# Expert rows weighed by four 64x64 products on the quarters of TensorE

### What does this kernel compute?

```python
q = (x @ w_query).astype(f32).reshape(B, T, H, 2, PEER_QUERY_DIM // 2)
...
experts = jnp.take_along_axis(cand_e, top_pos, axis=-1)
g = jax.nn.softmax(top_s, axis=-1)
...
u = expert_down[e].astype(f32)
hdn = jax.nn.gelu(jnp.einsum('chkd,cd->chk', u, xt.astype(f32)))
return jnp.einsum('chk,chkd->cd', gt * hdn, expert_up[e].astype(f32))
...
h = h + peer_ffn(rms_norm(h, norm2_g[layer]), ...)
return rms_norm(h, norm_f_g)
```

### What does the change do?

The 128x128 diagonal matrix of a slot becomes a 128x64 one, `pairs` (ones where the partition modulo 64 equals the column) scaled by the coefficient. Each slot is four products of 64 partitions by 64 columns of weights and 512 columns of data. Quarter (r, c) takes the tokens of half r and the features of half c, and adds into bank r, partitions of half c. So a bank holds 64 tokens, with features 0 to 511 on its lower partitions and 512 to 1023 on its upper ones. `h` is put into the banks first, by four products with quarters of the identity. VectorE no longer adds rows in the last step: TensorE weighs all 16. The sums of squares of the last norm come from ScalarE's squares of the banks; a product with `pairs` adds the two halves of a token's features, VectorE adds the small constant, GpSimd takes the power -0.5. The output is stored in eight blocks of 64x512.

```diff
-                for half in range(2):
-                    last = mm(banks[expert_bank(s, half)][:, :], diag[:, k, :], up_row(n, cols[half]), start, half in stop)
-                last.then_inc(up_used, 1)
...
+QUARTERS = ((0, 0), (1, 1), (0, 1), (1, 0))
...
+        sides = [slice(0, HD), slice(HD, P)]
...
+            def weigh_quarters(t, k, row, stop=False):
+
+                for r, c in QUARTERS:
+                    last = mm(expert_bank(t, r)[sides[c], :], diag[sides[r], k, sides[c]], row[sides[r], cols[c]], False, stop)
+                return last
+
+            def begin_with_h(t):
+
+                for r, c in QUARTERS:
+                    mm(expert_bank(t, r)[sides[c], :], ident[sides[r], sides[r]], xs[sides[r], t, cols[c]], True, False)
...
+            def sum_squares(t):
+
+                pe.wait_ge(ssq3, 2 * t + 2)
+                mm(banks[6][:, 2 * t:2 * t + 2], pairs, stat[:, SQUARES[t]:SQUARES[t] + 2]).then_inc(sum_mm, 1)
...
@@ in weigh_turn, the loops over steps
                 pe.wait_ge(up_in[k % RING], (2 * s + k // RING + 1) * 16)
-                for half in range(2):
-                    last = mm(banks[2 * t + half][:, :], diag[:, k, :], ring_up[:, k % RING, cols[half]], False, False)
-                last.then_inc(up_used, 1)
+                pe.nop(nofuse=True)
+                weigh_quarters(t, k, ring_up[:, k % RING, :]).then_inc(up_used, 1)
...
@@ TensorE, the last step
-            for nth, k in enumerate(WEIGHED):
-                weigh(k, LAST, stop=(1,) if k == WEIGHED[-1] else (), nth=nth)
-            for nth, k in enumerate(HALVED):
-                last = weigh_half(k, len(WEIGHED) + nth, stop=k == HALVED[-1])
...
+            for k in range(SLOTS):
+                weigh(k, LAST, stop=k == SLOTS - 1)
+            sum_squares(1)
...
@@ ScalarE
-                act.activation(diag[:, k, :], ident[:, :], ACT.Copy, scale=of_slot(cof, s, k)).then_inc(diag_ready, 1)
...
+                act.activation(diag[:, k, :], pairs, ACT.Copy, scale=of_slot(cof, s, k)).then_inc(diag_ready, 1)
...
+            def square_out(t, r):
+                at_sum = SQUARES[t] + r
+                act.activation(gt[:, 1, r * 512:(r + 1) * 512], expert_bank(t, r)[:, :], ACT.Square, scale=float(DM ** -0.5),
+                               accum_out=stat[:, at_sum:at_sum + 1]).then_inc(ssq3, 1)
...
@@ VectorE, the end
-            for k in ADDED[:-1]:
-                link(add_row(k))
-            add_row(ADDED[-1]).then_inc(added, 1)
...
-            for k in HALVED:
-                link(add_row(k, cols[1]))
...
+            dve.wait_ge(up_used, STEPS * SLOTS)
+            dve.tensor_tensor(out=out_tile(1, 1), in0=expert_bank(1, 1)[:, :], in1=gfp, op=ALU.mult).then_inc(hg_ready, 1)
             dve.wait_ge(ssq3, 3)
...
+            sum_out(1)
             dve.wait_ge(rstd3, 2)
```

More of the change, by code:

```diff
@@ L52 @@
 LAG = 5
-ADDED = (1, 3, 5, 7, 9, 11)
-HALVED = (13, 14, 15)
-WEIGHED = [k for k in range(SLOTS) if k not in ADDED + HALVED]
+QUARTERS = ((0, 0), (1, 1), (0, 1), (1, 0))
 TAIL = STEPS * SLOTS - SLOTS - LAG
@@ L150, in block_program @@
         xTv = view(xT, 0, 8, 256)
-        gfb = view(xT, 0, 1024)
+        gfp = view(xT, 0, 512)
         oTv = view(oT, 0, 8, 256)
@@ L254, in block_program @@
         d_stat = in_b(16)
+        pairs = in_b(P)
         assert at[0] <= 5376
@@ L306, in block_program @@
         q_mm, q_cp, qt_mm, qt_cp, key_mm = (sem(n) for n in ("q_mm", "q_cp", "qt_mm", "qt_cp", "key_mm"))
-        qd_cp, added = sem("qd_cp"), sem("added")
+        qd_cp, pairs_ready = sem("qd_cp"), sem("pairs_ready")
         keys_read, top_ready, exp_ready, soft_ready = (sem(n) for n in ("keys_read", "top_ready", "exp_ready", "soft_ready"))
@@ L314, in block_program @@
         xn_in = sem("xn_in")
-        hy_ready, ssq3, out_ready, out_sem = sem("hy_ready"), sem("ssq3"), sem("out_ready"), sem("out_sem")
-        half_used, hg_ready, out_act = sem("half_used"), sem("hg_ready"), sem("out_act")
+        ssq3, sum_mm, sum_held = sem("ssq3"), sem("sum_mm"), sem("sum_held")
+        out_ready, out_sem, hg_ready, out_act = sem("out_ready"), sem("out_sem"), sem("hg_ready"), sem("out_act")
         own_dve, own_act, own_pool = sem("own_dve"), sem("own_act"), sem("own_pool")
@@ L387, in of_slot, with expert_bank @@
             return table[:, bass.ds(s * TOP + k, 1)]
-        def expert_bank(s, half):
-            return 2 * tile_of(s) + half
+        sides = [slice(0, HD), slice(HD, P)]
+        def expert_bank(t, r):
+            return banks[2 * t + r]
         w_in = a["w_in"]
@@ L399, in block_program, with out_tile @@
         xn1 = gt[:, 1, 0:DM]
-        def out1(half):
-            return gt[:, 1, DM + half * 512:DM + (half + 1) * 512]
+        def out_tile(t, r):
+            return xs[:, 0, r * 512:(r + 1) * 512] if t == 0 else gt[:, 1, DM + r * 512:DM + (r + 1) * 512]
+        SQUARES, FACTOR = (24, 28), (20, 22)
         first_qT = [banks[6][:, 0:P], banks[7][:, 256:256 + P]]
@@ L498, in _, with store @@
             sp.wait_ge(wo_mm, 4)
-            sp.dma_start(gfb, a["norm_f_g"].rearrange("(o n) -> o n", o=1).broadcast_to([P, DM])).then_inc(gf_in, 16)
-            sp.wait_ge(out_ready, 1)
-            sp.dma_start(out[tok_rows[0], :], xs[:, 0, :]).then_inc(out_sem, 16)
-            for half in range(2):
-                sp.wait_ge((out_ready, out_act)[half], (2, 1)[half])
-                sp.dma_start(out[tok_rows[1], cols[half]], out1(half)).then_inc(out_sem, 16)
-            sp.wait_ge(out_sem, 48)
+            for c in range(2):
+                sp.dma_start(gfp[sides[c], :], a["norm_f_g"].rearrange("(o n) -> o n", o=1)[:, cols[c]].broadcast_to([HD, 512])).then_inc(gf_in, 16)
+            def store(t, r):
+                for c in range(2):
+                    sp.dma_start(out[t * P + r * HD:t * P + (r + 1) * HD, cols[c]], out_tile(t, r)[sides[c], :]).then_inc(out_sem, 16)
+            for r in range(2):
+                sp.wait_ge(out_ready, r + 1)
+                store(0, r)
+            sp.wait_ge(out_act, 1)
+            store(1, 1)
+            sp.wait_ge(out_ready, 3)
+            store(1, 0)
+            sp.wait_ge(out_sem, 8 * 16)
         @block.gpsimd
@@ L519, in rstd @@
                 return pool.tensor_tensor(out=dst, in0=dst, in1=stat[:, 63:64], op=ALU.pow)
-            own.link(pool.memset(stat[:, 63:64], -0.5))
+            own.link(pool.memset(stat[:, 62:64], -0.5))
             for t in range(2):
@@ L621, in rstd_h, with rstd_out @@
                 pool.tensor_scalar(out=per_token(HALF, t), in0=of_h, scalar1=0.5, scalar2=None, op0=ALU.mult).then_inc(rstd2, 1)
+            pool.wait_ge(pv_mm, len(UNITS))
+            pool.tensor_tensor(out=pairs.rearrange("p (c n) -> p c n", c=2), in0=bc(ident[:, 0:1], [[0, 2], [1, HD]]),
+                               in1=bc(ident[:, HD:HD + 1], [[0, 2], [1, HD]]), op=ALU.add).then_inc(pairs_ready, 1)
             rstd_h(0)
+            def rstd_out(t):
+                pool.wait_ge(sum_held, t + 1)
+                both = stat[:, FACTOR[t]:FACTOR[t] + 2]
+                pool.tensor_tensor(out=both, in0=both, in1=stat[:, 62:64], op=ALU.pow).then_inc(rstd3, 1)
             def gather(row, arrived, table, k, s):
@@ L675, in _ @@
                     rstd_h(1)
-                if n == 10 * SLOTS:
-                    pool.wait_ge(ssq3, 1)
-                    rstd(stat[:, 26:27], stat[:, 24:25], DM).then_inc(rstd3, 1)
+                if n == LAST * SLOTS:
+                    rstd_out(0)
                 up(n)
@@ L683, in _ @@
                         done += 1
-            pool.wait_ge(ssq3, 3)
-            own.link(pool.tensor_tensor(out=stat[:, 27:28], in0=stat[:, 28:29], in1=stat[:, 29:30], op=ALU.add))
-            pool.tensor_tensor(out=stat[:, 27:28], in0=stat[:, 27:28], in1=stat[:, 63:64], op=ALU.pow).then_inc(rstd3, 1)
+            rstd_out(1)
         @block.scalar
@@ L872, in diagonal @@
                     act.wait_ge(up_used, (s - 1) * SLOTS + k + 1)
-                act.activation(diag[:, k, :], ident[:, :], ACT.Copy, scale=of_slot(cof, s, k)).then_inc(diag_ready, 1)
+                act.activation(diag[:, k, :], pairs, ACT.Copy, scale=of_slot(cof, s, k)).then_inc(diag_ready, 1)
+            act.wait_ge(pairs_ready, 1)
             mergedT_copy(0)
@@ L896, in _ @@
                 if s == NH + 1:
-                    act.wait_ge(hy_ready, 1)
-                    act.activation(gt[:, 1, 0:DM], xs[:, 0, :], ACT.Square, accum_out=stat[:, 24:25]).then_inc(ssq3, 1)
+                    act.wait_ge(up_used, NH * SLOTS)
+                    for r in range(2):
+                        square_out(0, r)
                 if s + 2 < STEPS:
@@ L906, in _ @@
                     fill_xn1()
-            for k in WEIGHED:
+            for k in range(SLOTS):
                 diagonal(k, LAST)
-            for nth, k in enumerate(HALVED):
[L910 to L913, removed]
+            act.wait_ge(up_used, STEPS * SLOTS)
+            square_out(1, 0)
```

(55 more changed lines are left out.)

### What does the profiler show before the change?

One profiled execution on the slowest core, in us unless ns is written; L12 is line 12 of the kernel. 1 busy time (PEld: TensorE's weight loads), 2 busy tenths in 40 slices (PEclk: granted clock), 3 DMA queues, 4 the chain that ended last, 5 costly groups with the idle time before them and its releaser, 6 DMA issues.

```text
span 955.9 us, 9232 instructions
## 1 busy us (share of the span) xinstructions
PE 770.5 (81%) x2510; PEld 413.4 (43%) x2510; DVE 559.8 (59%) x1476; ACT 173.7 (18%) x534; POOL 582.8 (61%) x720
## 2 busy tenths in 40 slices
PE   7999999999797868577896579769683949776776
PEld 4988778465453334234342234223332424222232
DVE  2456565268897556655656565666654655664434
ACT  2233333110320202021202020203020202011010
POOL 7875431036676666666666666666666666667664
PEclk9999999999899998987999879979997979999999
DMA  9946522849999999999999989999999999999997
GB/s 274 225 140 230 207 102 70 314 162 380 374 365 394 339 404 333 368 362 341 347 365 350 411 311 361 373 355 380 360 360 387 325 377 325 376 392 381 353 370 285
DMA packets 103733, 308.96 MB, mean 323 GB/s; under 512 B 22673, under 2 KB 27537, under 8 KB 103697
## 3 DMA queue, kind: packets, MB, share of 16 engines
q0 software_dynamic: 73792, 268.48, 74.6%
q1 hardware_dynamic: 24768, 39.91, 12.4%
q10 hardware_dynamic: 5136, 0.15, 0.4%
HBM read 306.93 MB, written 1.05 MB: 322 GB/s over the span
## 4 chain that ended last, share of the span: by engine, by line
PE 44%; another core or an unknown queue 26%; POOL 10%; issue 9%; DMA 4%; ACT 2%; DVE 2%; ACTq 1%; POOLq 0%; DVEq 0%
PE bank L1499 39%; POOL region_w L627 7%; DMA region_w<-in_expert_up,chosen 3%; PE xn_ps L1499 3%; PE bank L1502 2%; POOL gates L627 1%; ACT pool_bd L873 1%; ACTq L711 1%; DMA gates<-in_expert_down,chosen 1%; POOL pool_bd L627 0%; POOL dn_spare L627 0%; ACT pool_bd L693 0%; DMA x_sb<-in_x 0%; ACT pool_bd L861 0%
## 5 line engine op out<-in xcount | busy, mean ns | idle before, releaser
L1499 PE MATMUL bank<-region_w,pool_bd 128*128 128x512 f32 (+2 forms) x1004 | 477.2, 616 | 82.1 <-DMA region_w<-in_expert_up,chosen 54.1
L627 POOL DMA_INDIRECT region_w<-in_expert_up,chosen x250 | 236.7, 947 | 166.9 <-issue 68.7
L1499 PEld LDWEIGHTS bank<-region_w,pool_bd 128*128 128x128 f32 x1004 | 189.3, 199 | 341.1 <-issue 306.8
L1355 DVE CUSTOM_DVE_ANT_0 region_w<-xn_ps,region_w 128x1024 f32<-128x1024 f32 x128 | 156.6, 1224 | 161.2 <-DMA region_w<-in_expert_down,chosen 116.6
L627 POOL DMA_INDIRECT region_w<-in_expert_down,chosen x128 | 121.1, 946 | 39.9 <-issue 37.1
L873 ACT ACTIVATE pool_bd<-ident,pool_bd 128x128 f32<-128x128 f32 x250 | 83.1, 392 | 176.0 <-PE bank L1499 87.9
L1355 DVE CUSTOM_DVE_ANT_0 gates<-xn_ps,gates 128x1024 f32<-128x1024 f32 x64 | 78.1, 1223 | 41.5 <-DMA gates<-in_expert_down,chosen 34.0
L693 ACT ACTIVATE pool_bd<-bank 128x256 f32<-128x256 f32 (+3 forms) x49 | 19.0, 388 | 356.2 <-remote 275.9
L627 POOL DMA_INDIRECT gates<-in_expert_down,chosen x64 | 61.7, 965 | 23.5 <-issue 18.3
L1502 PE MATMUL bank<-ident,pool_bd 128*128 128x128 f32 x30 | 8.2, 366 | 73.9 <-ACT pool_bd L693 66.3
L1499 PE MATMUL bank<-region_q,oT 128*128 (+1 forms) x240 | 54.7, 379 | 1.7 <-issue 1.7
(11 more groups left out here) (283 smaller groups left out, 821.7 us busy)
## 6 DMA issues: line engine op xcount, KB each, us to landing
region_q<-in_w_in SPq DMA_DIRECT2D x4, 2048.0 KB, 8.4
region_q<-in_w_query SPq DMA_DIRECT2D x1, 6144.0 KB, 22.8
region_w<-in_expert_up,chosen POOLq DMA_INDIRECT x250
region_w<-in_w_out SPq DMA_DIRECT2D x1, 3072.0 KB, 21.1
x_sb<-in_x SPq DMA_DIRECT2D x4, 512.0 KB, 4.2
region_q<-in_w_in SPq DMA_DIRECT2D x2, 1024.0 KB, 10.1
region_q<-in_w_in SPq DMA_DIRECT2D x16, 128.0 KB, 3.1
region_w<-in_wb_nsa SPq DMA_DIRECT2D x1, 2048.0 KB, 13.9
```

The lines of the kernel that those rows point to most:

```text
L627: pool.indirect_dma_start(out=row, out_offset=None, in_=table, in_offset=bass.IndirectOffsetOnAxis(ap=of_slot(chosen, s, k), axis=0)).then ...
L1355: dve.tensor_tensor_reduce(out=row, in0=xn_ps[:, :], in1=row, scale=1.0, scalar=0.0, op0=ALU.mult, op1=ALU.add, accum_out=hdn[:, k:k + 1]) ...
L1499: return pe.matmul(out_, lhsT, rhs, start=start, stop=stop)
```

### What were the times without the change?

| | |
|---|---|
| time, median of 3 runs | 958.08 us (955.58 to 967.55) |
| profiled execution: time, span | 957.75 us, 955.9 us |
| mean granted TensorE clock | 0.947 of full speed |
| busy: TensorE products / weight loads | 770.5 us (81%) / 413.4 us (43%) |
| busy: VectorE / ScalarE / GpSimd | 559.8 us (59%) / 173.7 us (18%) / 582.8 us (61%) |
| gathers' share of the 16 DMA engines | 74.6%, 268.48 MB |
| chain that ended last | TensorE 44%, another core or an unknown queue 26%, GpSimd 10%, issue 9%, DMA 4% |

### Faster or slower?

The edit cost 1.1% of the run time.

The changed kernel takes 970.22 us (median of 28 runs, 966.85 to 973.34) against 961.75 us before (28 runs, 953.17 to 971.77): ratio 1.0112, 95% interval 1.0091 to 1.0133. It is slower by about one per cent.

A forecast was written before the change was run, and what follows sets the result against it. From about 400 us the gathers were taken as the bound, with TensorE mattering only when it holds their buffers. Savings of 14 us in the expert steps and 3 us net at the end made 17 us: 941 us, range 919 to 957.

The forecast's parts named there:

- 14 saved in the expert steps: From 400 to 800 us: 383 instead of about 350 GB/s would save 34 us; under half counted, 14 us.
- 3 at the end: At the end: row additions and TensorE's backlog lose about 4 us, squares and extra product add about 1.5; 3 net.
- Transfers bind: Expert steps from about 400 us: gathers are the bound, DMA engines at 0.99 with 383 GB/s, so most TensorE saving is off-path.
- The backlog vanishes, so the ring covers a pause: Expert steps: TensorE's backlog after a pause, 12.72 us for six slots, vanishes at once; eight up rows then cover a pause.
- The overlap of the quarters: Each slot's products: four quarters work side by side in the array, an estimated 0.5 us a slot against 1.85.
- a slot at 0.5 us: Each slot's products on TensorE: four quarters side by side estimated at 0.5 us, against 1.85 us before.
- products that do not overlap: Strongest way to be slower: a slot needs 3.7 us, 200 slots add about 260 us, 1,215 us; no separate chance given.
- the prediction's own row: Trace evidence for side-by-side work: 64 records of 128 columns on 32-column strips in 1.95 us, 30 ns each.
- the two squares in a row and the extra product: At the end: ScalarE's two squares in a row and the extra product add about 1.5 us.

The follow-up runs named there:

- three traces with the old products: Kernel before as it was (961.75 us), with eight no-ops behind each slot (median 974.66 us), and with gathers of 512 instead of 1024 numbers a row (963.31 us).

### Why was the prediction wrong?

**The outcome and its main cause.** The forecast was 941 us, 17 less than before: 14 saved in the expert steps and 3 at the end. Instead the kernel became about one per cent slower (970.22 against 961.75 us). The change makes each slot four products instead of two, 16 matmul and weight-load instructions instead of 8. With that many, TensorE often stops inside a slot, at a pitch of 0.7 to 2.1 us a record, and this loss the forecast did not have. The clearest test is three runs of the changed kernel with an end of nearly the same length (16.2 to 17.0 us from the last gather's issue). With half of the products left out in all steps it took 957.94 us; with them left out in the last two steps alone 966.09; with all four products, each of half the columns, 966.78. So four products a slot cost 8 to 9 us more than two, and making them shorter gave hardly anything back. The old kernel, with each product merely cut into two of half the columns, lost about one per cent too (967.07 against 959.78 us), at a granted clock of 0.909; with four runs that is only just clear of noise (ratio 1.0007 to 1.0193). GpSimd's waits for up buffers, from 430 to 930 us, fit this but would not show it alone: 83.7 us in the changed kernel and 85.6 with the old products split, against 76.1 with half of the products left out and 73.5 to 80.3 in three traces with the old products.

**"Transfers bind" was the step that failed first.** The prediction read the DMA engines' busy share of 0.99 at 383 GB/s as the limit, and counted 14 us for running the slow stretches nearer to it. With half the bytes gathered the old kernel took the same time (0.9993) at a DMA share of about 0.66. What its trace shows in their place is GpSimd's issue, 1.25 us a gather: 512 gathers are 640 of the 737 us from the first gather (204.6 us) to the last (941.85 us), and only the 97 us of waits between them could be saved. No run changed that issue itself, so that it sets the pace is read from the trace, not tested.

**"The backlog vanishes, so the ring covers a pause" did not hold either.** It said that a product short enough would end the up gathers' waits. They were 76.1 us even with half of the products left out and hardly a slot broken. TensorE then stood 98.2 us instead of 69.2 ahead of its transposes of the queries, which need ScalarE's copies: its order is fixed, so a row done early does not let it pass a transpose that must wait. Why ScalarE's copies come so late is open; their own waits end mostly on releasers that the trace does not name.

**The overlap of the quarters was right, its length was not.** The prediction put a slot at 0.5 us, and named products that do not overlap as the strongest danger, at 1,215 us. They do overlap: at the full clock a slot adds 0.86 us to a row of slots, half of the old kernel's 1.72, where four products in turn, of half an old slot each, would add about 3.4. The Trainium skill, page "TensorEngine Tiling (Array Packing)", section "Tiling Modes", says that tiles work independently and can load weights and multiply in parallel; for the products the trace agrees (0.86 us a slot). The 0.5 us did not follow from the prediction's own row: at its 30 ns for a record of 128 columns, eight records of 512 columns come to about 1.0 us. Besides, the granted clock fell from between 0.86 and 1.00 to between 0.71 and 0.79 (stretches from 400 to 900 us; its levels are 1.2 and 2.4 GHz), and six slots in a row took 6.84 us at a granted clock of 0.78, 1.14 us each; the old kernel's six took 12.72 us at 0.82. That the slot is longer than forecast is not the cause of the loss: with products of half the columns the time stayed (966.78 us), and with half of the products left out it fell (957.94 us) at a clock of 0.789.

**The end was expected to save 3 us and lost 6.7,** of the 12.1 us by which the changed kernel's profiled execution is longer. From the last gather's issue to the last product it took 12.45 instead of 8.17 us: TensorE came to the last slots with a backlog from its pauses, and VectorE no longer took rows off it. How much is due to which was not separated; with two quarters in the last two steps the whole end shortened by 3.8 us, and the old kernel with split products, where VectorE still took its rows, needed 15.3 us for it instead of 14.1. From the last product to the end of the span it took 8.3 instead of 5.9 us, where the two squares in a row and the extra product were put at 1.5. The other 5.4 us are steps that ran slower. They are the less certain part of this sum: the runs of the kernel before alone range from 953.17 to 971.77 us, while its end was as short in each of three traces (12.7 to 14.1 us).

**What stays open is why TensorE stops.** Not the loops: written out, the kernel kept its loss (1.0090) and its broken slots. The Trainium skill, page "Runtime: NRT & Kernel Launch", section "Instruction fetch mechanics", says that a taken branch outside the window already fetched stalls for its code; that is not what this kernel loses by. Not full DMA engines: at a share of about 0.65 as many slots broke. Not the quarters, and not the clock: the old kernel with split products stops in the same way, at a clock of 0.909. And the number alone is not enough: from 100 to 200 us the changed kernel runs 529 product records with TensorE 98.47% busy, while GpSimd issues no gather (its first comes at 205.50 us). Whether the gathers' issue is the partner was not tried. All timed runs were recorded by the profiler, which writes a record for each product, so a part of the recording in these pauses is not excluded.

### What carries over to other kernels?

A DMA share near 1 does not show that bytes bind: halve the bytes and see whether the time moves, before counting gains in GB/s. When a product is cut into pieces that run side by side, count the instructions as well as the columns, and look in the timeline for groups that break off where nothing waits. An engine that works in a fixed order may, when its work becomes shorter, only move its waiting to the next step that another engine must feed.

### What did the runs show of the hardware that was not expected?

- Gathers of 256 KB and of 512 KB were issued at the same pace where GpSimd did not wait, 1.25 us each (0.95 busy and 0.30 of issue), and the old kernel took as long with either; the DMA share went from 0.97 to 0.65 from 600 to 700 us.
- Four quarter products of 512 columns, side by side, took 0.86 us at the full clock, half of two products on the full array (1.72 us).
- TensorE stopped between products of one slot at a pitch of about 1.4 us (688.15, 689.56, 690.95 us), with the clock high (split products) and low (quarters), in loops and in straight code.
